# First work unit of a hybrid conv and linear-recurrence layer: weight loads moved ahead of the last row tiles, second-half projections by pairs of row tiles, recurrence taps by halves

**Profiler page.** One profiled execution on the slowest core, in us unless ns is written; L12 is line 12 of the kernel. 1 busy time (PEld: TensorE's weight loads), 2 busy tenths in 40 slices (PEclk: granted clock), 3 DMA queues, 4 the chain that ended last, 5 costly groups with the idle time before them and its releaser, 6 DMA issues.

```text
span 962.0 us, 17029 instructions; the slowest of 8 cores (960.4 to 962.0 us)
## 1 busy us (share of the span) xinstructions
PE 943.9 (98%) x4698; PEld 423.0 (44%) x4698; DVE 790.9 (82%) x852; ACT 823.0 (86%) x1173; POOL 156.5 (16%) x281
## 2 busy tenths in 40 slices
PE   5999999999999999999999999999999999999997
PEld 3544444444444444444444444444444444444444
DVE  4799999998898888888888888888887887877644
ACT  5799999999988998988998988998888988888622
POOL 1422222221211112211112211111100001000000
PEclk9999999999999999999999999999999999999999
DMA  8958777987445566445566446554334554330352
GB/s 254 196 106 148 133 133 132 151 154 149 97 109 113 111 143 129 105 110 118 110 143 129 106 106 122 110 121 98 77 79 88 110 110 87 77 81 23 109 176 109
DMA packets 48187, 114.51 MB, mean 119 GB/s; under 512 B 28257, under 2 KB 28513, under 8 KB 44386
## 3 DMA queue, kind: packets, MB, share of 16 engines
q0 software_dynamic: 7344, 53.48, 34.3%
q1 hardware_dynamic: 40322, 59.65, 21.5%
q10 hardware_dynamic: 432, 0.30, 0.1%
HBM read 143.83 MB, written 16.78 MB: 167 GB/s over the span
## 4 chain that ended last, share of the span: by engine, by line
PE 97%; DMA 1%; DVE 1%; issue 1%; ACT 1%; SPq 0%; POOL 0%; DVEq 0%; ACTq 0%; POOLq 0%
PE ps L503 68%; PE ps L618 23%; PE ps L555 1%; DMA Y<-x 1%; PE ps L558 1%; PE ps L567 1%; PE ps L583 1%; PE ps L516 0%; PE ps L594 0%; PE ps L631 0%; PE ps L587 0%; PE ps L572 0%; DVE l L1037 0%; DVE xn L1162 0%; ACT cS L752 0%
## 5 line engine op out<-in xcount | busy, mean ns | idle before, releaser
L503 PE MATMUL ps<-xnT,wbuf 128*128 128x512 bf16 x3056 | 681.1, 379 | 0.0
L503 PEld LDWEIGHTS ps<-xnT,wbuf 128*128 128x128 bf16 x3056 | 295.0, 98 | 367.5 <-issue 19.6
L618 PE MATMUL ps<-wout,Y 128*128 128x512 bf16 x1008 | 225.4, 379 | 0.8 <-ACT cA L874 0.8
L618 PEld LDWEIGHTS ps<-wout,Y 128*128 128x128 bf16 x1008 | 98.6, 98 | 119.9 <-issue 1.2
L1037 DVE SCALAR_TENSOR_TENSOR l<-l,PAR,l 128x1024 f32<-128x1024 f32 x96 | 123.2, 1284 | 11.7 <-POOL l L400 2.2
L392 POOL TENSOR_TENSOR sto<-sto,mhalf 128x1 f32<-128x1 f32 x31 | 30.8, 993 | 352.5 <-DVE sto L1147 352.5
L1072 DVE SCALAR_TENSOR_TENSOR cB<-cA,PAR,cB 128x1024 f32<-128x1024 f32 x64 | 82.1, 1283 | 6.4 <-POOL cA L414 3.0
L1129 DVE TENSOR_TENSOR_SCAN l<-l,HS 128x1024 f32<-128x1024 f32 x32 | 75.2, 2351 | 7.2 <-DVE l L1121 7.2
L1175 DVE TENSOR_TENSOR xr<-ps,xr 128x512 f32<-128x512 f32 x55 | 37.6, 687 | 46.6 <-PE ps L618 46.6
L807 ACT ACTIVATE cSG<-ps 128x512 f32<-128x512 f32 x64 | 38.1, 596 | 32.5 <-PE ps L503 32.5
L1115 DVE SCALAR_TENSOR_TENSOR l<-l,l 128x1024 f32<-128x1024 f32 x32 | 39.2, 1224 | 31.3 <-ACT l L822 31.3
(11 more groups left out here) (114 smaller groups left out, 1161.6 us busy)
## 6 DMA issues: line engine op xcount, KB each, us to landing
wbuf<-w_in_r POOLq DMA_DIRECT2D x29, 1536.0 KB, 14.7
xin<-x SPq DMA_DIRECT2D x28, 512.0 KB, 4.2
xr<-x SPq DMA_DIRECT2D x28, 512.0 KB, 14.5
out<-xr SPq DMA_DIRECT2D x27, 512.0 KB, 2.7
Y<-x SPq DMA_DIRECT2D x8, 512.0 KB, 12.2
wout<-w_out_r POOLq DMA_DIRECT2D x8, 512.0 KB, 16.1
wbuf<-w_in_r POOLq DMA_DIRECT2D x13, 256.0 KB, 12.0
l<-w_in_r SPq DMA_DIRECT2D x4, 512.0 KB, 15.2
```

What stands on the lines that cost most here:

```text
L503: last = h.matmul(b, lhsT=wbuf[s][:, kk, k, :], rhs=xnT[m % 2][:, k, half(i)], start=(k == 0), stop=(k == NK - 1))
L618: last = h.matmul(bank[b], lhsT=y_block(m, t, c), rhs=wout[:, c, half(i)], start=(c == 0), stop=(c == 15))
```

**Old kernel.**

| what | value |
|---|---|
| median of three runs | 962.8 us |
| lowest, highest | 962.58, 1144.12 us |
| the profiled execution | 963.05 us, span 962.0 us |
| spans of the 8 cores | 960.4 to 962.0 us |
| TensorE busy | 943.9 us, 98% of the span |
| ScalarE busy | 823.0 us, 86% |
| VectorE busy | 790.9 us, 82% |
| chain that ended last | TensorE 97% |

**Reference program.**

```python
def reference(x, ln_g, w_in, conv_w, lru_conv_w, lru_conv_b, w_a, b_a, w_i, b_i,
              lam, conv_out_g, lru_out_g, w_out, final_g):
    xn = rms_norm(x, ln_g)
    proj = jnp.einsum('bsd,de->bse', xn, w_in)      # 1024 -> 6 * 1024
    b_gate, c_gate, x_conv, g_conv, x_lru, g_lru = jnp.split(proj, splits, axis=-1)
    # group A: B * conv_w3(C * x_A)
    y_conv = b_gate * causal_depthwise_conv(c_gate * x_conv, conv_w)
    y_conv = headwise_rms_norm(y_conv, 8, conv_out_g) * jax.nn.silu(g_conv)
    # group B: real-gated linear recurrent unit
    u = causal_depthwise_conv(x_lru, lru_conv_w) + lru_conv_b       # width 4
    r = jax.nn.sigmoid(per_head(u, w_a) + b_a)                      # 16 heads of 64
    i = jax.nn.sigmoid(per_head(u, w_i) + b_i)
    log_a = 8.0 * r * jax.nn.log_sigmoid(lam)
    a = jnp.exp(log_a)
    drive = jnp.sqrt(-jnp.expm1(2.0 * log_a)) * (i * u)
    h = scan(h_t = a_t * h_{t-1} + drive_t)
    y_lru = headwise_rms_norm(h, 16, lru_out_g) * jax.nn.silu(g_lru)
    h = x + jnp.einsum('bse,ed->bsd', jnp.concatenate([y_conv, y_lru], -1), w_out)
    return rms_norm(h, final_g)
```

**Change tried.**

- The staging load of GL's weights is queued behind row tile 5 instead of behind tile 7; GC's and CC's stay behind tile 7. GL's cast goes from ScalarE to VectorE, and so do the copies of the transposed tiles 5 and 6.
- The 26 identity matmuls are gone. The second halves of X, XC and GL are computed by pairs of row tiles (`proj_pair`, 128x256), in between the transposes; GL's first half comes earlier, and the order of the later groups is GC 0, then the second pairs, CC 0, GC 1, CC 1, the gates, BB.
- ScalarE takes the squares of tiles 5, 6 and 7 in between its first evacuations, not ahead of them.
- The taps of the recurrence's short convolution and their cast go by halves in unit 0, so that they can begin with the first half of X; the exchanged gate weights are spread in unit 3, not in unit 0.

The declarations of semaphores are left out of the diff.

```diff
--- before.py
+++ after.py
@@ -29,7 +29,7 @@
          ("CC", 0), ("XC", 1), ("CC", 1), ("GC", 1), ("BB", 0), ("BB", 1))
 
 ORDER0 = (("X", 0), ("XC", 0), ("GL", 0), ("X", 1), ("GC", 0), ("XC", 1),
-          ("CC", 0), ("CC", 1), ("GL", 1), ("GC", 1), ("BB", 0), ("BB", 1))
+          ("GL", 1), ("GC", 1), ("CC", 0), ("CC", 1), ("BB", 0), ("BB", 1))
 
 ORDER1 = (("X", 0), ("X", 1), ("XC", 0), ("XC", 1), ("CC", 0), ("GL", 0),
           ("GC", 0), ("GL", 1), ("CC", 1), ("GC", 1), ("BB", 0), ("BB", 1))
@@ -37,8 +37,6 @@
 WOUT_AT = {1: (0,), 2: (1,), 3: (2,), 4: (3,), 5: (4, 5), 6: (6,), 7: (7,)}
 
 FIRST = ("X", "XC", "GL", "GC", "CC")
-
-CAST_BY_DVE = ("X", "XC", "GC", "CC")
 
 ROOT_BY_ACT = (0, 1, 2, 3, 4, 7)
 
@@ -143,7 +141,7 @@
     d_w = [sem("d_w%d" % i) for i in range(2)]
 
     d_ws = [sem("d_ws" + k) for k in FIRST]
-    v_W, a_W = sem("v_W"), sem("a_W")
+    v_W, v_T0 = sem("v_W"), sem("v_T0")
     d_wk = [[sem("d_wk%d%s" % (u, k)) for k in KINDS] for u in range(2)]
     d_w2 = [sem("d_w2" + k) for k in KINDS]
     d_wo = [sem("d_wo%d" % i) for i in range(8)]
@@ -174,9 +172,7 @@
 
     def xt_done(g):
 
-        if g in (5, 6):
-            return a_XT, g - 4
-        return v_XT, g + 1 if g < 5 else g - 1
+        return v_XT, g + 1
 
     def pow_at(g):
 
@@ -186,10 +182,8 @@
     last_x, last_p = xr_of(LAST)[0], xr_of(LAST - 3)[0]
 
     def w_ready(u, kind):
-        if u == 0 and kind == "GL":
-            return a_W, 1
-        if u == 0 and kind in CAST_BY_DVE:
-            return v_W, CAST_BY_DVE.index(kind) + 1
+        if u == 0 and kind in FIRST:
+            return v_W, FIRST.index(kind) + 1
         if u < 2:
             return d_wk[u][KINDS.index(kind)], 16
         if u == 2:
@@ -328,9 +322,12 @@
         for g in (1, 2, 3):
             load_x(h, g)
         load_w(h, "XC")
-        for g in (4, 5, 6, 7):
+        for g in (4, 5):
             load_x(h, g)
-        for kind in ("GL", "GC", "CC"):
+        load_w(h, "GL")
+        for g in (6, 7):
+            load_x(h, g)
+        for kind in ("GC", "CC"):
             load_w(h, kind)
         h.dma_start(out=ones[:], in_=ones_d).then_inc(d_nrm, 16)
         h.dma_start(out=blk[:], in_=blk_d).then_inc(d_nrm, 16)
@@ -439,7 +436,7 @@
         halo_a(h, 0)
         pow_in(h, 5)
         pow_in(h, 6)
-        h.wait_ge(d_ws[FIRST.index("GL")], 16)
+        h.wait_ge(d_x0[7], 16)
         h.dma_start(out=gw_in, in_=gw_d.rearrange("p (g e) -> p g e", e=64)).then_inc(d_gw, 16)
         cast_kind(h, 0, 5)
         for k in (0, 1, 4, 2, 3, 5):
@@ -451,11 +448,11 @@
                 cast_second(h, "X")
                 save_x(h, u)
                 cast_second(h, "XC")
+                cast_second(h, "GL")
+                pow_in(h, 8)
+                cast_second(h, "GC")
                 cast_second(h, "CC")
-                pow_in(h, 8)
                 save_a(h, u)
-                cast_second(h, "GL")
-                cast_second(h, "GC")
                 cast_second(h, "BB")
                 pow_in(h, 9)
                 save_h(h, u)
@@ -481,10 +478,7 @@
         m, s = u // 8, u % 2
         if i == 0:
             h.wait_ge(*w_ready(u, kind))
-        if kind == "X" and m == 0:
-            h.wait_ge(*xt_done(6))
-            h.wait_ge(*xt_done(7))
-        elif kind == "X":
+        if kind == "X" and m:
             for k in range(2):
                 h.wait_ge(d_T[k], 16 * (4 * (m - 1) + 2 * i + 2))
         if u == 0 and q == 1:
@@ -518,10 +512,20 @@
         if t % 4 == 3:
             last.then_inc(e_proj["X"], 1)
 
-    def keep_warm(h, n):
-
-        for _ in range(n):
-            h.matmul(bank[2][:, 0:128], lhsT=idb[:], rhs=idb[:], start=True, stop=True)
+    def proj_pair(h, kind, t):
+
+        b = pbank(0, kind, 1)
+        if t == 4 and kind != "X":
+            h.wait_ge(*{"XC": (a_XC, 1), "GL": (a_SL, 1)}[kind])
+        for g in (t, t + 1):
+            h.wait_ge(*xt_done(g))
+        cols = slice((t - 4) * 128, (t - 2) * 128)
+        last = None
+        for k in range(NK):
+            last = h.matmul(b[:, cols], lhsT=wbuf[0][:, KINDS.index(kind), k, :],
+                            rhs=xnT[0][:, k, t * 128:(t + 2) * 128], start=(k == 0), stop=(k == NK - 1))
+        if t == 6:
+            last.then_inc(e_proj[kind], 1)
 
     def aux_free(h, kind, k):
 
@@ -543,6 +547,7 @@
         b = aux_free(h, kind, 2 * u + i)
         if u == 0:
             h.wait_ge(v_gw, 2)
+            h.wait_ge(v_T0, 4)
         h.wait_ge(v_U, 4 * u + 4)
         if by_block(u):
             if i == 1:
@@ -671,18 +676,28 @@
             if u == 0:
                 proj(h, u, 1)
                 transposes(h, 4)
-                keep_warm(h, 8)
                 transposes(h, 5)
-                proj_first(h, 4)
-                keep_warm(h, 12)
-                proj_first(h, 5)
+                proj(h, u, 2)
+                proj_pair(h, "X", 4)
+                proj_pair(h, "XC", 4)
                 transposes(h, 6)
-                keep_warm(h, 6)
+                proj_pair(h, "GL", 4)
                 transposes(h, 7)
-                proj(h, u, 2)
-                proj_first(h, 6)
-                proj_first(h, 7)
-            elif u < NU:
+                proj(h, u, 4)
+                proj_pair(h, "X", 6)
+                proj_pair(h, "XC", 6)
+                proj_pair(h, "GL", 6)
+                proj(h, u, 8)
+                proj(h, u, 7)
+                proj(h, u, 9)
+                gate(h, u, 0, 0)
+                gate(h, u, 0, 1)
+                gate(h, u, 1, 0)
+                gate(h, u, 1, 1)
+                proj(h, u, 10)
+                proj(h, u, 11)
+                continue
+            if u < NU:
                 proj(h, u, 0)
                 proj(h, u, 1)
                 proj(h, u, 2)
@@ -712,18 +727,13 @@
             elif out_of(u) is not None and u != NU and out_of(u) not in (NG - 8, NG - 7):
                 out_half(h, out_of(u), 1)
             if u < NU:
-                if u == 0:
-                    proj(h, u, 4)
                 proj(h, u, 5)
                 proj(h, u, 6)
-                if u == 0:
-                    proj(h, u, 7)
                 gate(h, u, 0, 0)
                 gate(h, u, 0, 1)
                 gate(h, u, 1, 0)
                 gate(h, u, 1, 1)
-                if u:
-                    proj(h, u, 7)
+                proj(h, u, 7)
                 proj(h, u, 8)
                 proj(h, u, 9)
                 proj(h, u, 10)
@@ -759,11 +769,6 @@
                      bias=epsb[:]).then_inc(a_LI, 1)
         h.wait_ge(a_LI, ROOT_BY_ACT.index(g) + 1)
         h.activation(out=st_i[s][:, 2:3], in_=st_i[s][:, 1:2], func=AF.Exp, scale=-0.5).then_inc(a_RI, 1)
-
-    def copy_xT(h, g):
-        h.wait_ge(e_T, g + 1)
-        h.activation(out=xnT[0][:, :, g * 128:(g + 1) * 128],
-                     in_=bank_bf[abank("T", g)].rearrange("p (k t) -> p k t", t=128), func=AF.Copy).then_inc(a_XT, 1)
 
     def copy_x(h, u, i):
         h.wait_ge(e_proj["X"], 2 * u + i + 1)
@@ -921,20 +926,14 @@
             h.wait_ge(e_g, i + 1)
             h.activation(out=lng[:, half(i)], in_=bank[i], func=AF.Copy).then_inc(a_g, 1)
         h.wait_ge(p_ini, NINI)
-        for g in range(8):
+        for g in range(5):
             square_row(h, "in", g)
-            if g in ROOT_BY_ACT:
-                rstd_in(h, g)
+            rstd_in(h, g)
             if g == 0:
                 h.wait_ge(d_par, 16)
                 h.activation(out=PAR[:, :, P_C], in_=PAR[:, :, P_LAM], func=AF.Exp, scale=-1.0).then_inc(a_par, 1)
                 h.wait_ge(a_par, 1)
                 h.activation(out=PAR[:, :, P_C], in_=PAR[:, :, P_C], func=AF.Ln, bias=oneb[:]).then_inc(a_par, 1)
-        copy_xT(h, 5)
-        h.wait_ge(d_ws[FIRST.index("GL")], 16)
-        h.activation(out=wbuf[0][:, KINDS.index("GL"), :, :].rearrange("p k e -> p (k e)"), in_=w_stage["GL"][:],
-                     func=AF.Copy).then_inc(a_W, 1)
-        copy_xT(h, 6)
         h.wait_ge(v_par, 3)
         for u in range(NU + 9):
             if 1 <= u <= 8:
@@ -965,22 +964,26 @@
                 sq_y(h, u)
                 continue
             if u == 0:
+                square_row(h, "in", 5)
                 copy_x(h, u, 0)
                 tap_x(h, u, 0)
+                square_row(h, "in", 6)
                 copy_xc(h, u, 0)
+                square_row(h, "in", 7)
+                rstd_in(h, 7)
+                silu_l(h, u, 0)
                 copy_x(h, u, 1)
                 tap_x(h, u, 1)
-                silu_l(h, u, 0)
                 silu_c(h, u, 0)
                 copy_xc(h, u, 1)
+                silu_l(h, u, 1)
                 square_row(h, "in", 8)
+                silu_c(h, u, 1)
+                square_row(h, "in", 9)
                 tanh_r(h, u, 0)
                 tanh_r(h, u, 1)
-                silu_l(h, u, 1)
                 tanh_i(h, u, 0)
                 tanh_i(h, u, 1)
-                square_row(h, "in", 9)
```

(50 more changed lines are left out.)

**Effect.** About level: a run takes 0.18% more time than it did.

The changed kernel takes 964.77 us, median of 20 runs (962.69 to 1160.08), against 962.85 us of the kernel before: a ratio of 1.0018 with a 95% interval of 1.001 to 1.0025. It is slower by 1.9 us, where 1.0 us less was forecast.

What follows compares the result with a forecast made beforehand. TensorE was taken to bound the kernel. Work of 21.5 us, 1.9 us less than before, with 0.9 us of waits gave a net gain of 1.0 us: 962.8 - 1.0 = 961.8 us, range 960.7 to 963.1.

Steps and rivals of the forecast that it cites:

- the forecast gain: Unit 0 on TensorE: 1.9 us less work, less 0.9 us of waits, for a net gain of 1.0 us.
- the rival: Early unit 0: gaps without fillers bring back the slow clock for some 4 us of work, 965 us; no separate chance.
- The step that TensorE bounds the kernel: TensorE is busy throughout 58 to 200 us, so the end moves by its gain in unit 0 unless something else becomes late.
- The term of the waits: Unit 0: 0.9 us of TensorE waits expected, with 0.8 us idle after transpose 4 because tile 5 comes no earlier.
- 21.5 us of work: XC's first half to BB's last: full groups 12.3 us, pair groups 5.3, transposes 2.4, gate matmuls 1.52.
- The base of 23.4 us: TensorE's time before the change, from the end of XC's first half to the end of BB's last half.
- The taps by halves should be done just ahead of the gates: Unit 0: the short convolution's taps, split by halves, were expected done just before the gate matmuls; no size given.

**Why the forecast of a gain of 1.0 us was wrong.**

**The main cause of the measured outcome is TensorE's clock.** The 26 identity matmuls kept TensorE busy between the transposes. Without the eight between transposes 4 and 5, TensorE stands idle until row tile 5 is normalised, up to 1.8 us; on some of the cores where it is that long, the granted clock falls from 2.4 to 1.2 GHz, and the next group of eight matmuls takes 2.9 to 3.4 us instead of 1.89. The two cores that fell ended at 963.3 and 963.6 us in the profile, the others at 960.3 to 961.7, and the slowest of eight is the time. With the idle lengthened by a later load of tile 5, three of eight profiled cores fell; with that longer idle filled by 56 identity matmuls, none did. When the changed kernel ran a second time on another chip, it took 964.64 us, and its executions in which no core ended late took 962.9 us, 0.2 us above the 962.7 us of before. That puts about 1.7 of the 1.9 us down to cores that fell, but executions picked for having no late core also leave out every other reason for being late. With eight identity matmuls back before transpose 5, and no profiled core fallen, 0.9 us of the 1.9 stayed (963.5 against 962.6 us). So the falls cost between 1.0 and 1.7 us, and the new order as such the rest. With the idle closed by 28 identity matmuls the kernel took 963.2 us and no profiled core fell; that some of this is overlong filling shows in transpose 5, which then never came earlier than 2.0 us after transpose 4.

The prediction had this mechanism as its strongest way to a slower kernel, at 965 us, and gave its range an upper end of 963.1 us. That was the wrong weight, and the first step that failed: it takes a fall on only one of eight cores. In 19 of the 24 undisturbed executions of the two measurements some core ended above 962.3 us; in the other five none ended later than 961.8. That the measured 964.8 us lies so near to the rival's 965 is luck. The rival took a fall to slow some 4 us of work, which at half the clock costs 4 us and makes 965.8 us once the forecast gain of 1.0 is taken off. A fall cost 1.2 to 1.7 us in the profiles (30.75 to 31.24 us from transpose 5 to the first norm matmul of unit 1, against 29.54 to 29.56 without a fall), and the gain was not there.

**The step that TensorE bounds the kernel and passes every gain or loss of unit 0 on held.** From the first norm matmul of unit 1 to the end each core takes 907.7 to 907.9 us, before and after. It does not hold for every gain: with VectorE's product of CC's first half moved behind the taps, 0.4 us of what unit 0 gained was lost behind it (908.2 us).

**The term of the waits was mis-sized.** For the stretch from the end of XC's first half to the end of BB the prediction added up 21.5 us of work, against 23.4 us that it took before on core 3, and put waits of 0.9 us on top. On core 1, which kept its clock, the stretch took 24.6 us after the change (21.32 to 45.90 us, the end of the first 16 of the 48 matmuls that began at 42.39). The sum of the work was about right; the waits came to 3.05 us: 1.45 before transpose 5, 0.20 before the third pair, 0.47 for the cast of GC's weights, 0.25 for ScalarE's SiLU that frees CC's bank, 0.46 and 0.22 at the gates. Of these the prediction had only the first, at 0.8 us. After transpose 5 the fillers and idles that were taken out come to about 1.3 us (on core 1 some 1.1 us of matmuls, by the starts in the timeline, and 0.22 us of waiting at the gates), the new waits to 1.6 us, with 0.2 us more because the gates run less closely, and the time from transpose 5 to the first norm matmul grew from 29.06 to 29.54 us. The gates alone account for more than that: on core 1, from the end of the group before them to the start of the group behind them, it is 1.6 us before and 2.2 after.

**The stretch was measured on a core that did not stand for the others.** The base of 23.4 us came from core 3 of the kernel before. Its row tile 5 was nearly ready when transpose 4 was done, and it idled 0.32 us there; cores 1, 2, 4 and 5 idled 1.17 to 1.31 us. On core 1 the same stretch took 24.5 us before, and so the 24.6 us after are no gain. The eight fillers before transpose 5 thus stood, on most cores, in a wait for data that the change could not shorten. Taking them out gave nothing there.

**"The taps by halves should be done just ahead of the gates" did not hold, for a reason in VectorE's order.** The product of CC's first half stood between the taps of the two halves. VectorE idled over 2 us for CC while the second half of X was ready, and the cast came 0.46 us late for the gates. With the product behind the taps, and the 28 identity matmuls, the kernel took 962.5 us in place of 963.2 on the same chip: 0.7 us that the change had in it and did not collect. The time from transpose 5 to the first norm matmul, 29.3 to 29.5 us with the 28 matmuls alone, fell to 28.0, about 1 us under the 29.06 of before, so this misplaced product is most of why the forecast gain was absent on cores that kept their clock. Even so the kernel only equals the one before (ratio 0.9996, 0.9986 to 1.0006), though its median core ends 0.6 us earlier (960.3 against 960.9 us).

Left open: what makes some cores end late where none falls, why four of ten cores with 1.80 us of idle or more kept their clock, and whether the chip matters beside the arrival of tile 5. The kernel with the product moved and no identity matmuls took 962.35 us with no fall; its longest idle in the profile was 1.71 us, but it ran on a chip of its own.

**What to carry to other kernels.**

A filler matmul in a wait for data costs nothing if it ends before the data comes (with eight of them back before transpose 5, the time from there to the first norm matmul stayed at 29.5 to 29.6 us), and it may be what holds the clock; before taking it out, look at how long the engine would stand idle without it, on every core, since one core that falls sets the time of all eight. Read such waits from several cores, as the one that happens to be profiled as slowest may be the one with the shortest wait. Filling beyond the wait delays every core: with 56 identity matmuls in an idle of some 2 us the median core ended 0.4 us later, although no core fell any more. And look at the median core beside the time, which is that of the slowest: a gain of 0.6 us on the one was within the uncertainty of the other.

**What the runs showed of the hardware.**

An idle of less than 2 us was enough for the clock to fall. Core 3 of the changed kernel idled 1.80 us, ran the next eight transposes in 0.75 us and the group behind them in 3.42, and had a granted clock of 1.00 again from 29 us on. The falls are not fixed by the idle's length alone: in one execution cores with 1.81, 1.82 and 1.83 us of idle did not fall, fell, and did not fall. With eight matmuls of 128 columns ahead of the idle all eight profiled cores kept the full clock, also the one whose transpose 5 came 2.47 us behind transpose 4, where the two cores that had fallen had 2.41 us. The Trainium skill, page "TensorE: Matmul & The Clock Gate", section "What's actually happening", describes such a gate, which passes half of the pulses after idleness and all of them under load, and says that the moment of a transition varies from run to run. This case's trace agrees: a mean granted clock of 0.59 behind the idle, and of three cores of one execution with the same idle within 0.02 us, one fell.

The time from transpose 5 to the first norm matmul repeated to 0.01 us on six of eight cores before, and on all six that kept their clock after. That makes such an internal interval a far finer measure than the time of the kernel, whose median over undisturbed executions is uncertain by 1 us.
